# One transpose of 36 columns for the two gates of a token tile, instead of two of 4 columns

### What does this kernel compute?

```python
gates = proj[..., OFF_GATE:] + b_gate
ic = _chunk_seq(jnp.swapaxes(i_pre, 1, 2))
fc = _chunk_seq(jnp.swapaxes(jax.nn.log_sigmoid(f_pre), 1, 2))
def step(carry, inp):
    b = jnp.cumsum(fb, axis=-1)
    D = jnp.where(tril, b[..., :, None] - b[..., None, :] + ib[..., None, :], -jnp.inf)
    ...
    m_new = jnp.maximum(bL + m, jnp.max(g, axis=-1))
```

### What was edited?

A new tile `gate_cols` has 36 columns for each token tile. Columns 0 to 3 take the masked input gates, columns 32 to 35 are `soft`, the log forget gates, and 4 to 31 stay zero from one GpSimd fill at the start. One transpose of 36 columns replaces the two of 4; the input rows land on partitions 0 to 3 and the forget rows on 32 to 35, all in bank M0. The vector of ones that the scan takes now starts at partition 32 too. In four blocks there are 16 transposes where there were 32.

```diff
-        soft, mag = sb("soft", [P, BT, HEADS]), sb("mag", [P, BT, HEADS])
+        LANE = 32
+        gate_cols = sb("gate_cols", [P, BT, LANE + HEADS])
+        soft, mag = gate_cols[:, :, LANE:], sb("mag", [P, BT, HEADS])
...
             nc.gpsimd.memset(tails[:], 0.0).then_inc(consts, 1)
+            own.after(nc.gpsimd.memset(gate_cols[:], 0.0))
             nc.gpsimd.memset(vn[:, :, :, DH:], 1.0).then_inc(consts, 1)
...
                 for i in range(BT):
-                    nc.tensor.transpose(ps[0:HEADS, M0, i * P:(i + 1) * P], gate_sets[:, b % 2, i, 0:HEADS], ident[:])
-                    ins = nc.tensor.transpose(ps[0:HEADS, M1, i * P:(i + 1) * P], soft[:, i], ident[:])
+                    ins = nc.tensor.transpose(ps[0:LANE + HEADS, M0, i * P:(i + 1) * P], gate_cols[:, i], ident[:])
                 ins.then_inc(rows_turned, 1)
...
-                own.after(nc.vector.tensor_tensor(i_gate, i_gate, there(absent), ALU.add))
+                own.after(nc.vector.tensor_tensor(gate_cols[:, :, 0:HEADS], i_gate, there(absent), ALU.add))
                 dve.wait_ge(softplus, b + 1)
-                own.after(nc.vector.scalar_tensor_tensor(soft[:], f_gate, 0.0, mag[:], ALU.min, ALU.subtract))
-                nc.vector.tensor_tensor(soft[:], soft[:], there(exists), ALU.mult).then_inc(gates_ready, 1)
+                own.after(nc.vector.scalar_tensor_tensor(soft, f_gate, 0.0, mag[:], ALU.min, ALU.subtract))
+                nc.vector.tensor_tensor(soft, soft, there(exists), ALU.mult).then_inc(gates_ready, 1)
...
-                one = ones[0:HEADS, 0:1]
-                f_rows, i_rows = ps[0:HEADS, M1], ps[0:HEADS, M0]
+                one = ones[LANE:LANE + HEADS, 0:1]
+                f_rows, i_rows = ps[LANE:LANE + HEADS, M0], ps[0:HEADS, M0]
```

### What did one profiled run look like?

One profiled execution on the slowest core, in us unless ns is written; L12 is line 12 of the kernel. 1 busy time (PEld: TensorE's weight loads), 2 busy tenths in 40 slices (PEclk: granted clock), 3 DMA queues, 4 the chain that ended last, 5 costly groups with the idle time before them and its releaser, 6 DMA issues.

```text
span 597.8 us, 9790 instructions; the slowest of 8 cores (593.4 to 597.8 us)
## 1 busy us (share of the span) xinstructions
PE 583.5 (98%) x3884; PEld 533.8 (89%) x3884; DVE 419.0 (70%) x699; ACT 297.4 (50%) x500; POOL 8.1 (1%) x24
## 2 busy tenths in 40 slices
PE   6999999999999999999899999999999999999995
PEld 5988998999899889889689998889989999999994
DVE  3749857736753699987799786878675566656654
ACT  5584741463254254646465564647554434443443
POOL 1000000000000001000000000000000000000000
PEclk9899999999999999999999999999999999999999
DMA  8934031022011115537846635435665655565611
GB/s 229 255 86 112 30 106 36 2 71 71 0 41 67 37 35 140 160 106 222 261 133 231 212 115 198 147 112 201 215 195 194 198 190 177 181 202 182 187 60 70
DMA packets 23052, 81.71 MB, mean 137 GB/s; under 512 B 2720, under 2 KB 2720, under 8 KB 23008
## 3 DMA queue, kind: packets, MB, share of 16 engines
q1 hardware_dynamic: 21600, 76.59, 40.3%
q0 software_dynamic: 1264, 4.46, 2.8%
q10 hardware_dynamic: 144, 0.05, 0.0%
HBM read 80.04 MB, written 1.05 MB: 136 GB/s over the span
## 4 chain that ended last, share of the span: by engine, by line
PE 87%; DVE 5%; DMA 4%; ACT 2%; issue 1%; SPq 0%; DVEq 0%; ACTq 0%
PE ps L430 21%; PE ps L432 21%; PE ps L431 20%; PE ps L441 8%; PE ps L442 7%; PE ps L899 4%; DMA raw<-in_w_out 2%; PE ps L539 2%; DMA raw<-in_x 2%; PE ps L525 1%; DVE conv L1492 1%; PE ps L569 1%; PE ps L773 1%; PE ps L555 1%; DVE conv L1560 0%
## 5 line engine op out<-in xcount | busy, mean ns | idle before, releaser
L1364 DVE TENSOR_TENSOR w_slots<-raw,w_slots 128x1024 fp32r<-128x1024 f32 x58 | 69.5, 1221 | 24.8 <-ACT w_slots L997 24.7
L1364 DVE TENSOR_TENSOR v_slots<-raw,v_slots 128x1024 fp32r<-128x1024 f32 (+1 forms) x59 | 70.5, 1222 | 19.2 <-ACT v_slots L997 19.0
L997 ACT ACTIVATE w_slots<-raw 128x1024 fp32r<-128x1024 f32 x58 | 59.3, 1049 | 4.6 <-DMA raw<-in_wq 3.1
L997 ACT ACTIVATE v_slots<-raw 128x1024 fp32r<-128x1024 f32 (+1 forms) x59 | 60.1, 1050 | 1.2 <-DMA raw<-in_wo 1.1
L430 PE MATMUL ps<-turned,w_slots 128*128 128x256 f32 x184 | 52.2, 284 | 0.0
L432 PE MATMUL ps<-turned,w_slots 128*128 128x256 f32 x184 | 52.1, 283 | 0.0
L431 PE MATMUL ps<-turned,w_slots 128*128 128x256 f32 x184 | 52.0, 283 | 0.0
L431 PE MATMUL ps<-turned,v_slots 128*128 128x256 f32 x168 | 47.1, 280 | 0.0
L432 PE MATMUL ps<-turned,v_slots 128*128 128x256 f32 x168 | 47.1, 280 | 0.0
L430 PE MATMUL ps<-turned,v_slots 128*128 128x256 f32 x168 | 47.0, 280 | 0.0
L441 PE MATMUL ps<-v_slots,late_slots 128*128 128x264 f32 x192 | 46.9, 287 | 0.0
(11 more groups left out here) (342 smaller groups left out, 1590.1 us busy)
## 6 DMA issues: line engine op xcount, KB each, us to landing
raw<-in_w_gate SPq DMA_DIRECT2D x22, 512.0 KB, 3.7
raw<-in_w_up SPq DMA_DIRECT2D x22, 512.0 KB, 4.5
raw<-in_w_down SPq DMA_DIRECT2D x22, 512.0 KB, 4.1
raw<-in_x SPq DMA_DIRECT2D x15, 512.0 KB, 4.3
raw<-in_wk SPq DMA_DIRECT2D x8, 512.0 KB, 3.8
raw<-in_w_out SPq DMA_DIRECT2D x8, 512.0 KB, 8.3
raw<-in_wq SPq DMA_DIRECT2D x8, 512.0 KB, 3.9
raw<-in_wv SPq DMA_DIRECT2D x8, 512.0 KB, 4.6
```

The costliest lines, as they stand in the source:

```text
L997: ins = nc.scalar.activation(hi, data, ACT.Copy)
L1364: ins = nc.vector.tensor_tensor(lo, data, hi.bitcast(F32), ALU.subtract)
```

### How long did it take before?

| | |
|---|---|
| time, median of 3 runs | 598.28 us (598.12 to 598.73) |
| profiled execution, its own time | 599.66 us |
| span of the profiled execution, slowest core | 597.8 us |
| spans of the 8 cores | 593.4 to 597.8 us |
| granted TensorE clock, mean of each core | 0.994 to 0.998 |
| TensorE matmul busy | 583.5 us (98%) |
| TensorE weight load busy | 533.8 us (89%) |
| VectorE busy | 419.0 us (70%) |
| ScalarE busy | 297.4 us (50%) |
| chain that ended last | PE 87%, DVE 5%, DMA 4%, ACT 2%, issue 1% |

### Faster or slower?

Change in run time: -0.3%.

The changed kernel takes 597.21 us (median of 9 runs, 596.14 to 598.64). The kernel before took 599.03 us in the 9 runs beside it; its first three, shown above, gave 598.28. One slow run of the kernel before, at 616.77 us, is left out of the ratio, and the median of the other eight is 598.88 us. The ratio is 0.997, with a 95% interval of 0.9958 to 0.9981: faster by 0.3%, or 1.1 to 2.5 us. The profiled execution has a span of 595.5 us on its slowest core, 590.9 to 595.5 us over the eight.

The account below looks back on a forecast made before the run. TensorE was taken to bound the kernel where the change acts: 16 transposes fewer at 0.11 us save 1.7 us, of which 1.4 us was expected to arrive, giving 596.9 us, range 596.1 to 598.4 us.

Parts of the forecast that it names:

- its likeliest case: Whole kernel: faster by over 0.2%, chance 0.52, against 0.40 for within 0.2% and 0.08 for slower by over 0.2%.
- A transpose costs the stream the distance between two starts: Gate transposes in TensorE's stream: each costs 0.11 us, not its recorded 0.27 us; 16 fewer save 1.7 us.
- The wider weight load of 36 columns is hidden: Gate transposes on TensorE: 36 columns load in the shadow of the matmul ahead, as even 128 do; no added cost.
- VectorE's work does not change: VectorE's reads from partition 32 instead of 0: same work on the same number of elements, no change expected.
- The GpSimd fill is absorbed: Kernel start: the fill delays the first matmuls by a few tenths, absorbed by the wait for the first tokens.
- Some of the saving is hidden where the chain leaves TensorE after the last block: Stretch from 219 to 299 us, through VectorE and output-weight loads: the last block's 0.43 us may vanish.
- The transfers of the output weights: Output-weight loads after the last block: transfers, up to 8.91 us for one, may land no earlier, limiting the saving.
- The slower end: Same late stretch: reordered VectorE and ScalarE splits make one load late, TensorE stands 2 to 3 us more, 599.6 us.

### Why was the prediction right?

The prediction was 596.9 us, within 596.1 to 598.4 us, and faster by over 0.2% was its likeliest case. The kernel took 597.21 us, with a ratio of 0.997 (0.9958 to 0.9981); the interval's near end lies at 0.19%, so that bound is all but cleared. That the time itself lies 0.3 us from the forecast is in part luck: the forecast took 1.4 us off 598.28 us, while the kernel before had a median of 598.88 us in the eight runs of the comparison, and the gain came out a little larger.

The main cause is that TensorE issues 16 transposes fewer in a stream that is the longest chain, at 0.11 us each. With every transpose of 36 columns issued twice, so that there are 32 again and all else stays as changed, the gain was gone: ratio 1.0006 (0.999 to 1.0021) to the kernel before, and 175.80 us from the first gate transpose to the first product of `spread_neg`, where the changed kernel has 174.19 us and the kernel before 175.69 us.

Point by point:

- A transpose costs the stream the distance between two starts, 0.11 us, and not its recorded 0.27 us. Right: 64 added transposes made the stretch 6.81 us longer, 0.106 us each; between the first gate transpose and TensorE's last sums of squares, ahead of the place where a little is hidden, they took 6.99 us, 0.109 each. By the recorded durations it would have been 17 us.
- The wider weight load of 36 columns is hidden, as one of 128 columns is. Right within 0.1 us: it takes 98 ns where one of 4 columns took 84, yet eight such transposes cost 0.79 us of the stream, as eight of 4 columns did. Over four blocks, 32 of 36 columns made TensorE's stream 0.10 us longer than 32 of 4 columns, and no run tells whether the load takes that.
- VectorE's work does not change. Right: the two scans take 1.39 us with their rows on partitions 32 to 35 and took 1.38 us with them on partitions 0 to 3, and the subtraction takes 0.68 us in both. The Trainium skill, "Vector Engine (DVE) Microarchitecture Reference", section "3.8 The reshape front-end and per-opcode configuration", says that an instruction of at most 32 partitions may read one group of 32 and write another for free. The trace agrees for a scan of 4 partitions that reads from 32 and writes from 0.
- The GpSimd fill is absorbed. Right that it holds the first matmuls back: they wait 2.4 to 2.5 us instead of 2.2 for `ident`. That it is absorbed is not contradicted, but not shown either: the first gate transpose comes at 63.17 us in the mean of the cores, 63.33 before, and the cores of one execution differ there by 3 to 4 us.
- Some of the saving is hidden where the chain leaves TensorE after the last block. Right in kind, and the size was a guess. It was put at 0.3 of 1.7 us, and 0.19 us went there: from the first of TensorE's last sums of squares to the tap of the next convolution ScalarE takes 2.44 us, where it took 2.25, because it now waits for VectorE's rows instead of TensorE's sums. With 16 transposes added in the last block alone 1.56 us arrived, and with 16 in block 0 alone the whole 1.73 us. On TensorE itself, up to those sums, the change saves 1.68 us on every core, where 16 x 0.109 would be 1.74 us; the 0.10 us by which 32 wide transposes were slower than 32 narrow ones is of the size of that difference. With 0.19 us hidden, 1.50 us are left at the end of that stretch, against 1.4 forecast.
- The transfers of the output weights could land no earlier and take the rest. They did not: from the first transpose of the heads to the end the least value over the cores is 306.6 us, and it was 306.5 us. That part varies by up to 3.0 us between the cores of one execution before the change and by 2.2 us after, so what the loads do above that floor cannot be told from noise. The slower end, one more load landing late for 599.6 us, did not come.

The difference of the medians, 598.88 - 597.21 = 1.7 us, is 0.2 us more than the 1.50 us that the traces locate. Both lie inside the interval of 1.1 to 2.5 us, and no cause is claimed for the rest.

### What carries over to other kernels?

In a TensorE stream without gaps, price a small transpose by the distance between two starts and not by its record: here, in runs of four or more in f32, each took 0.11 us with 4, 36 or 128 columns, against records of 0.27 us. So data of a few columns each is worth gathering into one transpose, even with zeros in between. The offset of 32 columns that puts the second part on partitions 32 to 35 cost VectorE nothing here; no other offset was tried. Where the saving is a few tenths of a per cent, compare the starts of two fixed instructions on every core: such a distance repeated within 0.04 us here, while the spans of the cores differed by over 4 us.

### What did the runs show of the hardware that was not expected?

The spread between cores and executions, larger than the effect, begins ahead of the first gate transpose, which came at 61.78 to 65.74 us in one execution of the changed kernel. Two of its cores differ as follows. Core 5, windows (us; busy time and count of PE, PEld, DVE, ACT, POOL; granted clock, DMA share, GB/s) and its wait for the first tokens:

```profile
14.00:20.00 6.00, 3.51 (x18) 3.51 (x18) 5.66 (x7) 6.00 (x8) 0.00 (x0) 0.74 0.63 206
20.00:21.00 1.00, 1.00 (x9) 1.00 (x8) 1.00 (x2) 0.58 (x2) 0.00 (x0) 0.83 0.00 0
```

```profile
PE ps L444 <- DVE x_slots L1362: 4.0, 1, 4.0
```

Core 7:

```profile
14.00:20.00 6.00, 5.83 (x48) 5.83 (x49) 5.93 (x7) 4.68 (x6) 0.00 (x0) 1.00 0.92 245
```

```profile
PE ps L444 <- DVE x_slots L1362: 1.7, 1, 1.7
```

Core 5 waited 4.0 us for the first tokens, core 7 waited 1.7 us, and after its wait core 5's granted clock was 0.74 in the mean of 14 to 20 us, so partly at the lower level of 1.2 GHz; core 7 stayed at 1.00, which is 2.4 GHz. The longer wait accounts for 2.3 us. The clock accounts for (1 - 0.74) x 6 + (1 - 0.83) x 1 = 1.7 us, an estimate from the two rows of core 5. Together that is 4.0 us, and core 5 reaches its first gate transpose 65.74 - 61.89 = 3.85 us later than core 7. So what spreads the cores ahead of the blocks is when their first tokens land and whether the clock falls after that wait, and the slowest core sets the metric. What decides the fall is not shown: core 1 of the same execution waited 2.2 us and had a granted clock of 0.72 from 14 to 20 us, core 0 waited 2.1 us and stayed at 1.00.
